# A decoder layer on eight cores: the order of the diagonal groups in attention, and the place of the next head's value weighting

**Trace summary.** One profiled execution on the slowest core, in us unless ns is written; L12 is line 12 of the kernel. 1 busy time (PEld: TensorE's weight loads), 2 busy tenths in 40 slices (PEclk: granted clock), 3 DMA queues, 4 the chain that ended last, 5 costly groups with the idle time before them and its releaser, 6 DMA issues. The chain is left out here.

```text
span 4726.5 us, 72364 instructions; the slowest of 8 cores (4684.8 to 4726.5 us)
## 1 busy us (share of the span) xinstructions
PE 3914.7 (83%) x25202; PEld 2042.2 (43%) x25202; DVE 1315.3 (28%) x2464; ACT 2302.1 (49%) x3134; POOL 1091.9 (23%) x1109
## 2 busy tenths in 40 slices
PE   2877777777753457898999999899999789999998
PEld 1333333333321224566666666544444344444443
DVE  4345354544552223112211221022222211111111
ACT  2555555555452225898889889722222222222221
POOL 3335343343550000111000000022222123333332
PEclk9999899999976778999999999999999989999999
DMA  5322232322204327887110110162231411111111
GB/s 155 63 54 63 54 72 54 54 56 59 48 19 107 107 98 176 191 167 172 54 53 7 53 54 9 44 211 81 72 116 63 156 68 54 54 54 54 54 54 54
DMA packets 230240, 376.68 MB, mean 80 GB/s; under 512 B 43251, under 2 KB 176627, under 8 KB 226820
## 3 DMA queue, kind: packets, MB, share of 16 engines
q1 hardware_dynamic: 188692, 310.90, 22.2%
q0 software_dynamic: 41200, 61.15, 6.5%
HBM read 273.65 MB, written 130.15 MB: 85 GB/s over the span
## 5 line engine op out<-in xcount | busy, mean ns | idle before, releaser
L964 ACT ACTIVATE pt<-pS,decay 128x1024 bf16<-128x1024 f32 x896 | 910.5, 1116 | 77.8 <-PE pS L910 71.9
L947 PE MATMUL pF<-Vw,pt 128*128 128x129 bf16 x7168 | 561.2, 222 | 58.0 <-DVE dS L1009 57.5
L947 PEld LDWEIGHTS pF<-Vw,pt 128*128 128x128 bf16 x7168 | 480.0, 98 | 261.4 <-issue 80.5
L910 PE MATMUL pS<-Qh,KT 128*128 128x512 bf16 x1792 | 536.5, 380 | 17.9 <-ACT pt L964 16.9
L1348 PE MATMUL pU<-m2T,WR 128*128 128x512 bf16 x2048 | 445.6, 380 | 2.0 <-DVE m2T L1429 2.0
L1477 POOL TENSOR_TENSOR hT<-rr 128x512 bf16<-128x512 bf16 x256 | 282.8, 1107 | 633.1 <-ACT rr L1401 633.1
L1362 PE MATMUL pW<-WR,hT 128*128 128x512 bf16 x1792 | 396.6, 379 | 7.7 <-DVE Xr L1436 7.7
L1401 ACT ACTIVATE rr<-pU 128x512 bf16<-128x512 f32 x256 | 153.1, 598 | 391.6 <-PE pU L1348 379.4
L289 PE MATMUL pM<-uT,Wk 128*128 128x512 bf16 x1024 | 261.4, 403 | 58.0 <-DVE xl L491 57.1
L1348 PEld LDWEIGHTS pU<-m2T,WR 128*128 128x128 bf16 x2048 | 200.8, 98 | 245.4 <-issue 5.3
L1009 DVE SCALAR_TENSOR_TENSOR dS<-pF,alpha,dS 128x129 f32<-128x129 f32 x224 | 63.3, 346 | 836.2 <-PE pF L947 836.2
(11 more groups left out here) (199 smaller groups left out, 5433.9 us busy)
## 6 DMA issues: line engine op xcount, KB each, us to landing
xt<-x SPq DMA_DIRECT2D x64, 512.0 KB, 13.3
v_s<-vst SPq DMA_DIRECT2D x16, 1032.0 KB, 12.0
Vp<-v_s SPq DMA_DIRECT2D x8, 2064.0 KB, 18.9
kt_s<-kst SPq DMA_DIRECT2D x16, 1024.0 KB, 5.8
xtA<-xo SPq DMA_DIRECT2D x8, 2048.0 KB, 13.8
KT<-kt_s SPq DMA_DIRECT2D x8, 2048.0 KB, 10.6
X<-xo SPq DMA_DIRECT2D x8, 2048.0 KB, 8.0
x_s<-X SPq DMA_DIRECT2D x8, 2048.0 KB, 7.4
```

The source lines that it names most:

```text
L910: ins = e.matmul(pS[s_][:, b, :], lhsT=KT[sl][:, kb * 128:(kb + 1) * 128], rhs=Qh[sl][:, i * 512:(i + 1) * 512], start=True, stop=True)
L947: ins = e.matmul(pF_[m // 2][:, (m % 2) * VW:(m % 2 + 1) * VW], lhsT=pt[n % 4][:, b, m * 128:(m + 1) * 128], rhs=Vw[sl][:, kb, :], start=( ...
L964: e.activation(out=pt[n % 4][:], in_=pS[n % 2][:], func=AF.Exp, bias=decay[:, i, c, h:h + 1], scale=1.0).then_inc(b_p, 1)
```

**Timings so far.**

| what | before |
|---|---|
| median of 3 runs | 4729.64 us |
| lowest and highest | 4723.26, 5134.52 us |
| the profiled execution | 4728.02 us |
| its span, slowest core (core 3) | 4726.5 us |
| TensorE busy | 3914.7 us (83%) |
| ScalarE busy | 2302.1 us (49%) |
| VectorE busy | 1315.3 us (28%) |
| exponential of 128x1024 with decay, L964 | 896 times, 1116 ns |
| granted TensorE clock, 2250 to 2850 us | 0.97 to 0.98 |

**Computes.**

```python
F = jnp.cumsum(log_f.astype(jnp.float32), axis=1)
F = jnp.transpose(F, (0, 2, 1))
for blk in range(S // BLOCK_Q):
    q0, q1 = blk * BLOCK_Q, (blk + 1) * BLOCK_Q
    s = jnp.einsum('bqhd,bkhd->bhqk', q[:, q0:q1], k[:, :q1]).astype(jnp.float32) * scale
    s = s + F[:, :, q0:q1, None] - F[:, :, None, :q1]
    s = jnp.where(q_pos[:, None] >= k_pos[None, :], s, -jnp.inf)
    p = jax.nn.softmax(s, axis=-1).astype(v.dtype)
    outs.append(jnp.einsum('bhqk,bkhd->bqhd', p, v[:, :q1]))
```

**Patch.** The list of groups of a tile is ordered anew: diagonal group 0, a third of the off-diagonal groups, diagonal group 1, a third, diagonal group 2, the rest. VectorE's wait before it reads `pD` moves with the last diagonal group. `Gh` of the next head is made in tile 3 instead of tile 0, and the seven weightings of its values in tiles 4 to 7 (one, then two a tile) instead of one in each of tiles 1 to 7.

```diff
                 groups = []
+
+                def diag_at(i, d):
+                    return (4 * i * d + 2) // 3
+
                 for h in range(NH):
                     for i in range(NOWN):
-                        groups += [(h, i, -1, d) for d in range(3)]
-                        groups += [(h, i, c, k) for c in range(i) for k in range(4)]
+
+                        off = [(h, i, c, k) for c in range(i) for k in range(4)]
+                        for d in range(3):
+                            groups += [(h, i, -1, d)] + off[diag_at(i, d):diag_at(i, d + 1)]
...
-                            e.wait_ge(b_pv, first_group(h, i) + 3)
+                            e.wait_ge(b_pv, first_group(h, i) + diag_at(i, 2) + 3)
...
                             if h + 1 < NH:
-                                if i == 0:
+
+                                if i == 3:
                                     dve_gh(e, h + 1)
-                                else:
-                                    dve_weigh(e, h + 1, i - 1)
+                                elif i > 3:
+                                    for c in range(max(2 * i - 9, 0), 2 * i - 7):
+                                        dve_weigh(e, h + 1, c)
```

**Effect.** New time over old: 0.9864, so faster.

The changed kernel takes 0.9864 of the time before, with a 95% interval of 0.982 to 0.9907: 1.4% faster, inside 2%. Its profiled execution took 4658.47 us against 4728.02 us, and a second one 4665.67 us. The medians over all executions (5028.6 us after, 4932.08 before) are set by those in which the cores of one die or both ran at a lower clock, up to 5086.57 and 5221.97 us, and the ratio leaves these out.

What follows compares the result with a forecast made beforehand. Attention was taken to be paced by ScalarE's exponentials. From 4730 us, 57 us for the stall and 26 us for the diagonal groups were subtracted, giving 4647 us, with a range of 4612 to 4690 us.

Steps and rivals of the forecast that it cites:

- The stall: First half of a head in attention: TensorE's six waits for VectorE's late evacuation of off-diagonal sums all vanish, 57 us.
- The diagonal groups: Three per attention tile: set apart, ScalarE idles less before them, 0.5 us for each of some 52 tiles, 26 us.
- TensorE stands idle between the exponentials: Attention, off-diagonal runs: ScalarE's exponentials set the pace at 1.02 us a group, and TensorE idles between them.
- The evacuation behind one diagonal group: Each attention tile: reading out off-diagonal sums, 1.13 us, should just fit in about 1.3 us left by two ScalarE steps.
- the way to the other side: Attention: evacuation doesn't fit, 1.25 us exposed at 56 tiles costs 70 us; with no diagonal saving, 4743 us.

**Why the prediction was right and wrong.**

**The time.** 4647 us was forecast, 83 us less. The changed kernel took 4658.47 and 4665.67 us, and the ratio of 0.9864 stands for 4729.64 x 0.0136 = 64 us. That the kernel gets faster, by less than 2%, was right; the gain was forecast too large. Of its two terms one was too small and the other came to nothing, so that the sum was nearer than its parts by luck.

**The main cause of the gain** is that VectorE no longer stands in front of a load that hasn't landed, while the sums that TensorE waits for lie unread behind it. With the weighting moved alone, the diagonal groups left together, the kernel took 0.9858 of the time before, and attention fell from 1234.4 to 1165.6 us; both parts together gave 1167.8 us. With the weighting left where it was and the values merely loaded first, TensorE's wait for the evacuation fell from 57.5 to 8.3 us and the time to 0.9874. With the diagonal groups apart and the weighting left where it was, the kernel was slower than before, 1.0048.

**The stall, forecast at 57 us, was mis-sized: it is worth about 66.** The prediction took all of TensorE's wait for the evacuation as the gain. The 57.5 us were TensorE's wait, but ScalarE sets the pace of attention, and its own waits before off-diagonal groups fell from 71.9 us to 5.7 with the weighting moved alone. After a wait TensorE must first finish a product and the next scores before ScalarE can go on, and did so at a lower clock (0.54 from 1990 to 2000 us): in the case shown, 13.62 us of TensorE's became 14.38 and 0.50 us of ScalarE's. The loss should have been read at the engine that sets the pace.

**The diagonal groups, forecast at 26 us, gave nothing: this step failed.** It said that, set apart, each of a tile's three diagonal groups would follow a full exponential of 1.02 us instead of one of 0.81, so that ScalarE would idle 0.42, 0.05 and 0.2 us before them instead of 0.42, 0.19 and 0.53. The premise holds for the third group alone: in the kernel before, the three take 1.02, 0.81 and 0.81 us in this order, so that the second already followed one of 1.02. After the change, the timeline of ScalarE over one tile shows:

```profile
2487.63 6.14 ACT L970 ACTIVATE pt<-pS,decay 128x1024 bf16<-128x1024 f32 x6 [0.16 <-issue]
2493.99 0.81 ACT L972 ACTIVATE pt<-pS 128x768 bf16<-128x768 f32 x1 [0.21 <-PE pS L925]
2494.88 8.15 ACT L970 ACTIVATE pt<-pS,decay 128x1024 bf16<-128x1024 f32 x8
2503.36 0.81 ACT L972 ACTIVATE pt<-pS 128x768 bf16<-128x768 f32 x1 [0.33 <-PE pS L925]
2504.25 8.15 ACT L970 ACTIVATE pt<-pS,decay 128x1024 bf16<-128x1024 f32 x8
2512.82 1.02 ACT L972 ACTIVATE pt<-pS 128x1024 bf16<-128x1024 f32 x1 [0.42 <-PE pS L925]
2513.74 7.14 ACT L970 ACTIVATE pt<-pS,decay 128x1024 bf16<-128x1024 f32 x7
```

The tile begins at 2512.82, so the lines show groups two and three of one tile, then group one of the next. The waits are 0.42 us for the first, 0.21 for the second (0.19 before) and 0.33 for the third (0.53 before, and 1.02 - 0.81 is 0.21): 0.96 in all against 1.14. And there is a second cost that the estimate left out. In a run, exponentials overlap: one takes 1.116 us, but eight take 8.16, so each further one adds 1.006. The last one ahead of a wait has nothing to overlap with and costs its full 1.116, and now three waits a tile come behind such an exponential instead of one: 2 x 0.11 = 0.22 us more. Counted from the start of the last exponential with decay ahead of each diagonal group (the end of its run less 1.116) to the next one behind it, the new order takes 2.23, 2.34 and 2.46 us, 7.02 in all. Two more off-diagonal exponentials are inside that than in the order before; without their 2 x 1.006 it is 5.01 us. In the kernel before, where such a run starts at 2499.61 and lasts 8.16 us, the same count from 2499.61 + 8.16 - 1.116 = 2506.65 to the next off-diagonal exponential at 2511.64 is 4.99 us. The three groups cost the same, together or apart. Over the whole of attention, with the weighting late in both, setting the groups apart took 4.4 us off ScalarE's idle time and added 6.6 us to its busy time.

Why the second group waits even behind a full exponential shows in TensorE's timeline around it (2493.67 is a product, 2494.13 the next group's scores):

```profile
2492.91 0.32 PE L923 MATMUL pS<-Qh,KT 128*128 128x384 bf16 x1
2493.07 0.32 PE L924 MATMUL pS<-Gh,KB 128*128 128x384 bf16 x1
2493.24 0.22 PE L925 MATMUL pS<-maskb,identb 128*128 128x128 bf16 x1
2493.29 0.33 PE L923 MATMUL pS<-Qh,KT 128*128 128x384 bf16 x1
2493.45 0.33 PE L924 MATMUL pS<-Gh,KB 128*128 128x384 bf16 x1
2493.61 0.22 PE L925 MATMUL pS<-maskb,identb 128*128 128x128 bf16 x1
2493.67 0.62 PE L953 MATMUL pF<-Vw,pt 128*128 128x129 bf16 x8
2494.13 0.59 PE L916 MATMUL pS<-Qh,KT 128*128 128x512 bf16 x2
2494.56 0.62 PE L953 MATMUL pF<-Vw,pt 128*128 128x129 bf16 x8
```

With two score buffers, these matmuls can begin only when the exponential two groups back has released one (it ends at 2487.63 + 6.14 - 1.006 = 2492.76), and must be done within the one exponential that still runs (to 2493.77). From the release 0.15 us pass before the first matmul, the six take about 0.76 us to issue (to 2493.67), and ScalarE starts 0.32 us after that, at 2493.99: 1.23 us in a slot of 1.01. The prediction counted a hand-over for the first group alone and made no such sum for the other two. Room elsewhere in the tile can't be carried over, as TensorE never gets further ahead than one buffer. That the length of the scores decides is shown: without the forget term's matmuls in the diagonal groups, ScalarE's waits before these groups fell from 74.6 to 15.9 us and attention by 57.1 us, though its waits before off-diagonal groups rose from 0.8 to 12.8 us.

The prediction also said that TensorE stands idle between the exponentials. It hardly does. In the kernel before it had an instruction under way in 139.99 of 150 us from 2400 to 2550 us. By the lines above, a group's two score matmuls take 0.43 us to issue and its eight products 0.46, which leaves about 0.12 us of each step of 1.01.

**The evacuation behind one diagonal group** instead of three was forecast to fit just. It fits: TensorE waited 0.2 us for it in all. It did so with VectorE free; with the groups apart and the weighting left in front of the late load, that wait grew from 57.5 to 76.8 us on the same core. So the loss that the prediction named as the way to the other side, an exposed evacuation, came only together with the late load, and not by way of 1.25 us at each tile.

**The overlap of exponentials.** It is 1.116 - 1.006 = 0.11 us here. The Trainium skill, page "ScalarE: Activation LUTs", section "What ACT_TABLE_LOAD costs", states that back-to-back ACTIVATEs overlap by about 93 ns; this trace agrees in kind, with 110 ns.

**What to carry to other kernels.**

Work for the next stage that waits on a load belongs, on an in-order engine, behind the point where the load has surely landed; otherwise everything later in that engine's list waits too, here 57.5 us of TensorE and 66 us of ScalarE, for one weighting of 1.2 us a head. Spreading heavy steps among light ones helps only if a buffer lets the producer get ahead: with two buffers, compare each heavy step, both hand-overs included, with the one consumer step it must hide behind, and look up which step it hides behind already. And read a stall at the engine that paces the stage, not at the one whose wait is named first.

**What the runs showed of the hardware.**

TensorE's granted clock fell during waits of 7.4 to 13.6 us and was still below full speed when work came back (0.67 in 2310 to 2315 us), and the first eight products then took 1.02 to 1.03 us instead of 0.62. The kernels with the weighting moved, the groups together or apart, held 1.00 from 1950 to 2950 us on core 3. The Trainium skill, page "TensorE: Matmul & The Clock Gate", section "What's actually happening", gives 1.2 GHz as the idle level; this case's trace agrees, with 0.50 of 2.4 GHz granted in 2150 to 2155 us, when TensorE was busy for 0.15 us.

The hand-overs between ScalarE and TensorE decided whether a group's scores fit behind an exponential: 0.15 us from the end of an exponential to the first matmul that waited for it, and 0.32 us from the issue of the last matmul of a group's scores to the start of the exponential that reads them.
